# 16-bit one-hots through a staging buffer, and new durations in the model that orders VectorE

### What is the reference?

```python
def one_block(xb):                                   # 128 tokens
    q = (xb @ w_q).reshape(PEER_BLOCK, PEER_HEADS, 2, PEER_DK_HALF)
    s = jnp.einsum('thcd,hcnd->thcn', q, keys, preferred_element_type=jnp.float32)
    sv, si = lax.top_k(s, PEER_TOPK)
    cand = (sv[:, :, 0, :, None] + sv[:, :, 1, None, :]).reshape(PEER_BLOCK, PEER_HEADS, PEER_TOPK * PEER_TOPK)
    cv, ci = lax.top_k(cand, PEER_TOPK)
    i0 = jnp.take_along_axis(si[:, :, 0], ci // PEER_TOPK, axis=-1)
    i1 = jnp.take_along_axis(si[:, :, 1], ci % PEER_TOPK, axis=-1)
    eid = i0 * PEER_N_KEYS + i1
    gate = jax.nn.softmax(cv, axis=-1)
    u = w_down[eid]
    act = jax.nn.gelu(jnp.einsum('td,thkd->thk', xb, u, preferred_element_type=jnp.float32), approximate=False)
    return jnp.einsum('thk,thkd->td', (gate * act).astype(xb.dtype), w_up[eid])
```

### What does the change do?

From the third block on (DIRECT = 2), the ids and the running number are kept in bf16, and the compare writes bf16 into one staging buffer with the four tokens innermost; ScalarE copies the first one-hot out of it and scales the second out of it, into the same two float32 buffers as before. VectorE waits for ScalarE's last scatter to be ready (hot_ready) in place of TensorE's (scat_done), which ScalarE now waits for. Constants move to make room. In the builder's model eight durations and the condition for a compare change, and with them the order.

```diff
@@ builder: buffers @@
+        DIRECT = 2
+        stage = at(29952, 512).bitcast(BF16).rearrange("p (c j t) -> p c j t", c=2, t=BATCH)
+        iota_t = consts[:, 128:384].bitcast(BF16).rearrange("p (j t) -> p j t", t=BATCH)
+        iota128 = at(E0 + 64, P)
+        idsT = at(48224, P).bitcast(BF16).rearrange("p (c n) -> p c n", c=2)
-        cand = at(E0, TOPK, TOPK)
+        cand = at(E0 + 256, TOPK, TOPK)
@@ builder: model @@
-        COST = {... "hot": 1.17, ...}
+        COST = {... "hot": 0.68, ...}
-                    yield ("step", (n, i), 1.72 if n in (0, DENSE) else 3.44)
+                    yield ("step", (n, i), 1.71 if n in (0, DENSE) else 3.42)
-                        yield ("scat", NBATCH * (n + 1) + i - 32, 0.95)
+                        yield ("scat", NBATCH * (n + 1) + i - 32, 0.88)
-                    self.ask(self.pool, 1.38, f, 3.0)
+                    self.ask(self.pool, 1.29, f, 3.0)
-                            self.ask(self.pe, 1.34, ("piece", self.at), 2.2)
+                            self.ask(self.pe, 1.29, ("piece", self.at), 2.2)
-                    m.done("turned", hot_next // NBATCH) and m.pe <= m.now + 6.5 and (hot_next < 3 or m.done("scated", hot_next - (3 if 2 < hot_next < NBATCH else 2))):
+                    m.done("turned", hot_next // NBATCH) and m.pe <= m.now + 6.5 and \
+                    (m.done("ready", hot_next - 1) if hot_next >= DIRECT * NBATCH else
+                     hot_next < 3 or m.done("scated", hot_next - (3 if 2 < hot_next < NBATCH else 2))):
                 m.put("hot", hot_next // NBATCH, hot_next % NBATCH)
-                m.end["ready", hot_next] = m.on_act(m.now, 1.3)
+                if hot_next < DIRECT * NBATCH:
+                    m.now += 0.5
+                    m.end["ready", hot_next] = m.on_act(m.now, 1.3)
+                else:
+                    m.end["ready", hot_next] = m.on_act(max(m.now, m.end["scated", hot_next - 2]), 1.85)
@@ GpSimd @@
+                pool.wait_ge(iota_done, 1)
+                pool.tensor_copy(iota_t, iota128.unsqueeze(2).broadcast_to([P, P, BATCH])).then_inc(iota_done, 1)
@@ VectorE: one_hots(n, q); for n < DIRECT as before @@
+                    if q or n > DIRECT:
+                        dve.wait_ge(hot_ready, g)
+                    ids = idsT
+                    full = [P, 2, P, BATCH]
+                    dve.tensor_tensor(stage, iota_t.unsqueeze(1).broadcast_to(full),
+                                      ids[:, :, BATCH * q:BATCH * (q + 1)].unsqueeze(2).broadcast_to(full),
                                       ALU.is_equal).then_inc(hot_compared, 1)
...
+                dve.wait_ge(iota_done, 2)
                 for s in plan:
@@ ScalarE: scaled(n, q) @@
                     act.wait_ge(hot_compared, g + 1)
+                    if n >= DIRECT:
+                        act.wait_ge(scat_done, g - 1)
+                        act.activation(buf[:, 0], stage[:, 0].rearrange("p j t -> p t j"), ACT.Copy)
                     for t in range(BATCH):
                         c = BATCH * q + t
-                        ins = act.activation(buf[:, 1, t, :], buf[:, 1, t, :], ACT.Copy, scale=ids[:, 2, c:c + 1])
+                        ins = act.activation(buf[:, 1, t, :], buf[:, 1, t, :] if n < DIRECT else stage[:, 1, :, t], ACT.Copy,
+                                             scale=coef[:, c:c + 1])
                     ins.then_inc(hot_ready, 1)
```

More of the change, by code:

```diff
@@ L79, in build_kernel @@
         ones = consts[:, 128:256]
-        eps = consts[:, 256:257]
+        eps = consts[:, 422:423]
         g1s, gms = consts[:, 257:265], consts[:, 265:273]
@@ L699, in build_kernel @@
         rowD = [at(o, D) for o in rows_at]
-        iota128 = consts[:, 128:256]
+        iota_t = consts[:, 128:384].bitcast(BF16).rearrange("p (j t) -> p j t", t=BATCH)
         best = small[:, 0:128].rearrange("p (h k) -> p h k", h=HEADS)
@@ L854, in build_kernel @@
         PARTS = 7
-        COST = {"dot": 1.15, "keys": 2.8, "ids": 5.75, "both": 7.0 / PARTS, "shift": 0.3, "gnorm": 0.9, "coef": 0.4, "hot": 1.17, "up": 1.23,
+        COST = {"dot": 1.15, "keys": 2.8, "ids": 5.75, "both": 7.0 / PARTS, "shift": 0.3, "gnorm": 0.9, "coef": 0.4, "hot": 0.68, "up": 1.23,
                 "slist": 9.5, "sgate": 0.8, "sdot": 1.2, "smask": 1.5, "sum": 1.15, "norm": 1.45, "ssum": 1.2, "snorm": 1.5,
@@ L2081, in one_hots @@
                         dve.wait_ge(xb_out[1], 32)
[L2082 to L2090, removed]
+                    if n < DIRECT:
+                        if g == NBATCH:
+                            dve.wait_ge(item_done, NI)
+                        if g >= (2 if n else 3):
+                            dve.wait_ge(scat_done, g - (1 if n else 2))
+                        ids = turnT if n else turnT0
+                        full = [P, 2, BATCH, P]
+                        dve.tensor_tensor(hot_of(g), iota128.unsqueeze(1).unsqueeze(1).broadcast_to(full),
+                                          ids[:, 0:2, BATCH * q:BATCH * (q + 1)].unsqueeze(3).broadcast_to(full),
+                                          ALU.is_equal).then_inc(hot_compared, 1)
+                        return
+                    if q or n > DIRECT:
[4 more added lines that the diff above has]
+                                      ids[:, :, BATCH * q:BATCH * (q + 1)].unsqueeze(2).broadcast_to(full),
                                       ALU.is_equal).then_inc(hot_compared, 1)
@@ L2377, in scaled @@
                     g = NBATCH * n + q
-                    buf, ids = hot_of(g), turnT if n else turnT0
+                    buf, coef = hot_of(g), (turnT if n else turnT0)[:, 2]
                     act.wait_ge(hot_compared, g + 1)
+                    if n >= DIRECT:
+                        act.wait_ge(scat_done, g - 1)
+                        act.activation(buf[:, 0], stage[:, 0].rearrange("p j t -> p t j"), ACT.Copy)
                     for t in range(BATCH):
                         c = BATCH * q + t
-                        ins = act.activation(buf[:, 1, t, :], buf[:, 1, t, :], ACT.Copy, scale=ids[:, 2, c:c + 1])
+                        ins = act.activation(buf[:, 1, t, :], buf[:, 1, t, :] if n < DIRECT else stage[:, 1, :, t], ACT.Copy,
+                                             scale=coef[:, c:c + 1])
                     ins.then_inc(hot_ready, 1)
@@ L2387, in scattered @@
                         act.wait_ge(turned, n)
-                        act.activation(turnT, psum[:, 6, 0:3 * P].rearrange("p (c n) -> p c n", c=3), ACT.Copy)\
-                           .then_inc(turn_here, 1)
+                        if n < DIRECT:
+                            act.activation(turnT[:, 0:2], psum[:, 6, 0:2 * P].rearrange("p (c n) -> p c n", c=2), ACT.Copy)
+                        else:
+                            act.activation(idsT, psum[:, 6, 0:2 * P].rearrange("p (c n) -> p c n", c=2), ACT.Copy)
+                        act.activation(turnT[:, 2], psum[:, 6, 2 * P:3 * P], ACT.Copy).then_inc(turn_here, 1)
                         if n == 1:
```

### What does the profiler show before the change?

The page is one execution under the profiler, slowest core; times in us unless marked ns, Lnnn a source line. Parts: engine busy times, 40 slices in busy tenths (PEclk is TensorE's granted clock), DMA queues, the critical chain, the costliest instruction groups (busy, mean ns, idle before and its releaser), DMA issues.

```text
span 3296.2 us, 33182 instructions
## 1 busy us (share of the span) xinstructions
PE 3069.3 (93%) x11349; PEld 1812.3 (55%) x11349; DVE 2489.9 (76%) x5098; ACT 781.2 (24%) x2068; POOL 1590.9 (48%) x1269
## 2 busy tenths in 40 slices
PE   8999799978998997788999999999999999997977
PEld 5677688857855754453545545545545545543422
DVE  2298434987979799998997799898898857645553
ACT  2001632023402002441504303403403403400000
POOL 0000002645456567762566756757657746544431
PEclk9999899989998798899999999999999999998999
DMA  3111366989899999999999999999999999899997
GB/s 129 45 39 57 129 222 238 402 322 353 300 345 381 367 365 359 368 361 353 401 392 364 369 399 367 370 409 382 356 409 375 361 410 358 318 411 409 395 410 271
DMA packets 326172, 1077.17 MB, mean 327 GB/s; under 512 B 40468, under 2 KB 73877, under 8 KB 325340
## 3 DMA queue, kind: packets, MB, share of 16 engines
q0 software_dynamic: 172416, 625.03, 49.4%
q1 hardware_dynamic: 119275, 428.87, 34.7%
q10 hardware_dynamic: 34312, 21.16, 2.1%
HBM read 1052.50 MB, written 23.94 MB: 327 GB/s over the span
## 4 chain that ended last, share of the span: by engine, by line
PE 61%; DMA 12%; DVE 10%; POOL 2%; ACT 2%; issue 2%; ACTq 1%; SPq 0%; DVEq 0%; POOLq 0%
PE psum L1702 43%; DMA arena<-in_w_up 6%; PE psum L1505 5%; DVE arena L2064 5%; PE psum L1549 5%; DMA arena<-in_w_down,arena 3%; PE psum L1551 2%; POOL arena L1437 2%; PE psum L1678 2%; ACTq L2324 1%; DMA arena<-in_w_q 1%; ACT arena L2351 1%; DVE arena L2089 1%; DMA arena<-in_cache_mv 1%; ACT L2249 0%
## 5 line engine op out<-in xcount | busy, mean ns | idle before, releaser
L1437 POOL DMA_INDIRECT arena<-in_w_down,arena x1024 | 1377.6, 1345 | 839.7 <-DVE arena L2064 645.1
L1702 PE MATMUL psum<-arena 128*128 128x512 f32 x3584 | 1599.4, 597 | 70.5 <-DMA arena<-in_w_up 65.9
L2064 DVE CUSTOM_DVE_ANT_0 arena<-arena 128x1024 f32<-128x1024 f32 x1024 | 1224.6, 1218 | 188.3 <-DMA arena<-in_w_down,arena 183.6
L1702 PEld LDWEIGHTS psum<-arena 128*128 128x128 f32 x3584 | 663.2, 191 | 863.6 <-issue 729.4
L1549 PE MATMUL psum<-arena 128*128 128x256 f32 (+2 forms) x1536 | 358.7, 387 | 22.0 <-DVEq L1867 11.9
L2089 DVE TENSOR_TENSOR arena<-constants,arena 128x1024 f32<-128x1024 f32 x224 | 273.3, 1223 | 104.3 <-PE psum L1505 86.4
L2382 ACT ACTIVATE arena<-arena 128x128 f32<-128x128 f32 x896 | 285.7, 390 | 271.3 <-DVE arena L2089 271.2
L1549 PEld LDWEIGHTS psum<-arena 128*128 128x128 f32 x1536 | 266.3, 194 | 102.9 <-DVEq L1867 13.7
L1505 PEld LDWEIGHTS psum<-arena 128*128 128x128 f32 x1792 | 237.9, 194 | 125.8 <-issue 80.6
L1505 PE MATMUL psum<-arena 128*128 128x128 f32 x1792 | 242.3, 279 | 19.0 <-ACT arena L2382 12.3
L2165 DVE SCALAR_TENSOR_TENSOR psum<-arena,psum 128x1024 f32<-128x1024 f32 x127 | 163.4, 1287 | 117.3 <-DMA arena<-in_w_up,arena 117.1
(11 more groups left out here) (320 smaller groups left out, 2034.6 us busy)
## 6 DMA issues: line engine op xcount, KB each, us to landing
arena<-in_w_up SPq DMA_DIRECT2D x512, 512.0 KB, 6.9
arena<-in_w_gates SPq DMA_DIRECT2D x96, 768.0 KB, 6.7
arena<-in_w_o SPq DMA_DIRECT2D x40, 512.0 KB, 6.8
arena<-in_w_q SPq DMA_DIRECT2D x32, 512.0 KB, 6.6
arena<-in_w_down,arena POOLq DMA_INDIRECT x1024, 8.3
arena<-in_w_chunks SPq DMA_DIRECT2D x26, 512.0 KB, 3.4
arena<-scratch_s POOLq DMA_DIRECT2D x64, 128.0 KB, 7.6
scratch_s<-arena ACTq DMA_DIRECT2D x11, 512.0 KB, 8.6
```

The source lines that it names most:

```text
L1437: pool.indirect_dma_start(dst, None, table, bass.IndirectOffsetOnAxis(ap=idN[:, n % 2, j:j + 1], axis=0)).then_inc(here, 16)
L1702: mm = pe.matmul(psum[:, 2 * (m % 2) + h, :], coef_block(m, s % NKEYS), wup[s % WUPR][:, h * 512:(h + 1) * 512], start=first, stop=end)
L2064: dve.tensor_tensor_reduce(row, row, rowD[slot_of["x", n]], 1.0, 0.0, ALU.mult, ALU.add, dots[:, n % 3, j:j + 1]).then_inc(row_used, 1)
```

### What were the times without the change?

| | before |
|---|---|
| time, median of 3 (lowest, highest) | 3307.62 us (3302.66, 3312.67) |
| profiled execution, its span | 3298.0 us, 3296.2 us |
| TensorE busy, mean granted clock | 3069.3 us (93%), 0.971 |
| VectorE busy | 2489.9 us (76%) |
| ScalarE busy | 781.2 us (24%) |
| GpSimd busy | 1590.9 us (48%) |
| moved by DMA | 1077.17 MB, mean 327 GB/s |
| one-hot compares on VectorE | 224, 273.3 us |

### What was expected?

TensorE was taken to set the pace in the one-hots of the third and later blocks, with a DMA-bound end; 13 of 16 us of transfers drawn ahead gave 3307.6 - 13, about 3294 us, 8 in 10 between 3255 and 3324.

### Did it help?

Change in run time: +0.52%.

The changed kernel takes 3322.71 us (median; 3318.41 to 3326.11), the kernel before 3304.83 us on the same chip: a ratio of 1.0052, 95% interval 1.004 to 1.0065. It is 17.9 us slower where 13 us less was forecast. The profiled execution took 3318.41 us, its span is 3316.6 us (before 3296.2 us).

The account below looks back on a forecast made before the run.

Parts of the forecast that it names:

- the sum: Whole kernel: 3307.6 - 13, about 3294 us, with the change acting in the one-hots of the third and later blocks.
- the strongest way to the other side: Before the dense passes: rows land later than the builder assumes, VectorE delays TensorE's projections 25 us, about 3332 us; slower 0.23.
- Estimated at 0.6 us: One-hot compares, third and later blocks: the change removes about half of each 1225 ns compare, estimate 0.6 us.
- a wait of 0.77 us for each scatter: Before each compare, third and later blocks: VectorE's wait for the scatter, 0.77 us in the row, is removed.
- TensorE hardly stalled: Dense passes: ScalarE's added copy, at most two 390 ns rows, fits under 4.3 us between compares, so TensorE should not stall.
- VectorE's freed time bought nothing: Four earlier blocks: rows dotted sooner only lengthen VectorE's 16.28 us wait before the last block's accumulation; about 44 us freed per block.
- The 13 us from the DMA-bound end: Last 32 scatters: 0.49 us spare per 4.33 us period, 16 us of transfers drawn out of the end, 13 us taken.

### Why was the prediction wrong?

**The main cause of the outcome is the builder's duration of a gathered row, 1.29 us in place of 1.38 us, in the order of VectorE's work ahead of the dense passes.** With this one number put back in the changed kernel it took 3305.3 us, as the kernel before (3305.3 us); with this one number set in the kernel before, without any staging, that took 3330.9 us. The staging's own code costs nothing that can be told: with it, in the order of before, the kernel took 3303.0 us. The shorter duration lets the greedy builder believe rows to be there sooner, so 326 dots in place of 310 stand in front of the first one-hot compare. That compare starts 23.1 us later, TensorE waits 55.1 us in place of 36.1 us for VectorE's gating and merging of the projections, and the first w_up multiply starts at 1491.1 us in place of 1468.4 us. The profiles of the eight kernels that ran part in the same way: where 302 or 310 dots stand in front, these waits are 33.4 to 36.6 us and the first multiply starts between 1465.6 and 1480.2 us; where 326 do, the waits are 55.1 and 59.5 us and it starts at 1491.1 and 1494.5 us. From there on TensorE is busy nearly throughout and little gives it back. (The 22.7 us compare one profile with another; the medians of the times differ by 17.9 us. Of the 22.7 us, 14.2 are idle time of TensorE and 8.5 are busy time for the same 6180 matmuls. With 310 dots that busy time was 1314.5 to 1324.3 us in four profiles, so these 8.5 us are not shown to come from the order.)

**The step that failed is the sum.** It was "3307.6 - 13": it took the one-hots of the third and later blocks as the place where the change acts, and had no term for the part of the model that also orders the work before them. The forecast did name that part as the strongest way to the other side, at 25 us and 3332 us, and the measured delay was 22.7 us; but it stood at a chance of 0.23 in all and not in the sum. Its mechanism was only partly right. It spoke of VectorE standing in front of rows that had not landed. Up to the first compare that idle time in front of the dots went from 43.6 to 50.8 us, but with 302 or 310 dots it was anything from 43.6 to 48.9 us; what clearly grew is the work of the 16 extra dots, by 20.0 us.

**The compare was sized well, the wait in front of it was not.** Estimated at 0.6 us, the compare measures 687 ns against 1225 ns. The page "VectorE: DVE Perf Modes" of the Trainium skill says in its section "Mode 2×_1P" that two results per cycle need 16-bit tensors with a step of one; the trace agrees, as with the four tokens innermost in bf16 the same 1024 elements take 0.56 of the time. The forecast also took off a wait of 0.77 us for each scatter. That is one row of the trace; the mean was 0.56 us (89.5 us over 160 compares). And the staging does not remove it: with the staging in the order of before this wait grew to 131.2 us, as VectorE then waited for ScalarE, and with 1.29 us for a row and no staging it fell to 12.8 us. The 16.6 us of the changed kernel come from the order.

**TensorE hardly stalled, as forecast.** Between 1745 and 2905 us it waited 2.2 us for one-hots, ScalarE's new copy of 681 ns included. With 1.29 us for a row and the float32 compare it waited 10.1 us there. That is what the shorter compare is good for, though the times of these two kernels do not tell them apart (1.0052 and 1.0069 of the time before, intervals overlap).

**VectorE's freed time bought nothing, as forecast, but the wait that grew was not its doing.** The last block's accumulation can't begin before the last dense block's coefficients are turned, and that is set by TensorE. The forecast had the freed time lengthen VectorE's wait in front of it, and it did grow from 16.28 to 97.10 us; but the row's duration did that. With the staging and 1.38 us the wait was 16.1 us, with 1.29 us and no staging 99.1 us. The section "Optimization Strategies" of the page "Perfetto Trace Analysis" of the Trainium skill advises to speed up those engines for which an idle matmul engine waits on the critical path. The trace agrees: from 1745 to 2905 us TensorE waited 0.4 us in the kernel before, for the DMA and for no other engine, and with the staging in the order of before, each of 160 compares 535 ns shorter, the time from the first w_up multiply to the end of the span was 1829.5 us against 1827.8 us.

**The 13 us from the DMA-bound end were sized too large, and put down to the wrong part of the change.** The forecast was that VectorE's freed time in the last 32 scatters would let rows be drawn ahead, and that 13 us of transfers would so come off the end, where TensorE waits for the DMA. The rows did come sooner: from the first accumulation to the start of the last, 530.3 us before (2728.1 to 3258.4 us) and 508.7 us after (2754.9 to 3263.6 us), with 409 GB/s in place of 363 in a half with scatters. But that, too, came with the row's duration: with 1.29 us and no staging it is 508.3 us and 405 GB/s, with the staging in the order of before 528.6 us and 380 GB/s. And it hardly shortened the end. From the first w_up multiply to the end of the span it is 1827.8 us before and 1825.5 us after: 2.3 us. From 2905 us on TensorE waited 51.8 us for pieces of w_up before and 50.1 us after. What is drawn ahead is rows, and the kernel ends with pieces of w_up: behind the start of the last accumulation came 37.8 us before and 53.0 us after. The windows near the end, of the kernel before and of the changed one (stretch, length, busy us of TensorE, its weight loads, VectorE, ScalarE and GpSimd, granted clock, DMA share, GB/s):

```profile
3240.00:3280.00 40.00, 35.70 (x79) 10.88 (x78) 14.39 (x13) 4.13 (x7) 2.81 (x3) 1.00 0.62 233
```

```profile
3260.00:3300.00 40.00, 39.75 (x89) 14.21 (x90) 6.65 (x7) 2.85 (x6) 0.00 (x0) 0.96 0.54 189
```

After the change TensorE is busy 39.75 of the last full 40 us while the DMA moves 189 GB/s: there it hardly waits for the DMA any more. Why the DMA-bound stretch ahead of that gave so little back, no run isolates. With 1.38 us kept up to the last projection and 1.29 us behind it, the kernel took 0.9984 (0.9974 to 0.9993) of the time before, so the staging and the new durations in the dense passes are together worth about 5 us, not 13. The staging in the order of before measured 0.9995 (0.9985 to 1.0006): a faster compare that the order makes no use of brings no time that can be told.

### What carries over to other kernels?

Where a model of durations makes the order of an engine's work, a number changed in it acts on every stage that it orders, also on those that the edit was not about; compare the two orders stage by stage before counting what the edit saves. A duration that fits one stage need not serve another: here the shorter row did no harm in the dense passes (0.9984 of the time with 1.38 us kept ahead of them) and, used ahead of them too, made that 1.0052. Where a change holds both a faster instruction and a new order, run each alone before saying which of them moved a wait: here the order alone moved VectorE's wait from 16.28 to 99.1 us, and the faster instruction alone left it at 15.4 us. And before an engine is made faster, look for the next event that it will have to wait for.

### What did the runs show of the hardware?

The ScalarE copy of 128x512 elements out of the staging buffer, which reads every fourth bf16, took 681 ns, and a scaling of 128x128 from there 401 ns against 390 ns from float32 rows that lie together: reading with a step cost little here, though type and step changed together. The same order of work, up to that point, started the first w_up multiply at 1468.4 us in the kernel before and at 1476.2 us with the staging in its order, and at 1480.2 and 1474.7 us in the changed kernel with 1.38 us throughout and with 1.38 us up to the last projection. The matmuls ahead of it (6179 or 6180 records) kept TensorE busy for 1314.5 to 1324.3 us in these four profiles.
